# Gated delta stage: the second gate's split and products moved, and VectorE alone makes both triangles

## The edit

The unit squares (`eye`) of each lane are laid behind the copy of its query-key scores, instead of all four ahead of the four copies. The first side block's last three products go ahead of the last lane's first transposes. The second side block's split into high and low moves to level 0 (ScalarE) and to the middle of level 2 (VectorE); its products move from eight pieces of three to one run of 18 in level 3, three behind the last level and three ahead of the last lane's second solve. The copy of the first side block goes from level 2 to level 0, and the copy of the second from ahead of the first new values to the end of ScalarE's trip. VectorE's weighing of the scores goes from levels 1 to 4 to levels 1, 3, 4 and 5. Both triangles of each lane are made by VectorE, one lane behind the last predicated copies, where GpSimd made one of them; TensorE waits for the last lane's predicated copy ahead of the first solve.

```diff
+    WEIGHED_AT = (1, 3, 4, 5)
 # ScalarE
                 for u in U:
+                    act.wait_ge(kq_done[u], i + 1)
+                    kk = whole(u).rearrange("p (c a n) -> p c a n", c=2, a=2)
+                    act.activation(both(vn[u]), kk[:, :, 1, :], ACT.Copy).then_inc(qk_copied[u], 1)
                     hold(act, m, out_done[u], i + 1)
                     act.activation(invs[u][:, :, :], pair(sq(m, "eye")), ACT.Copy).then_inc(eye_laid[u], 1)
-                for u in U:
-                    act.wait_ge(kq_done[u], i + 1)
-                    kk = ...
-                    act.activation(both(vn[u]), kk[:, :, 1, :], ACT.Copy).then_inc(qk_copied[u], 1)
...
-                    if lv == 2:
-                        side.high(act, i, 1)
-                        side.copy(act, i, 0)
-                side.copy(act, i, 1)
+                    if lv == 0:
+                        side.copy(act, i, 0)
+                        side.high(act, i, 1)
...
                     last.then_inc(vn_done[u], 1)
+                side.copy(act, i, 1)
 # GpSimd
-                for u in U:
-                    pool.wait_ge(inv_done[u], (i + 1) * (NL + 1))
-                    pool.wait_ge(y_copied[u], (i + 1) * NL)
-                    pool.wait_ge(p_done[u], (i + 1) * NL)
-                    pool.tensor_tensor(invt[u][:, 2:4, :], invs[u][:, :, :], pair(sq(m, "ge")), ALU.mult).then_inc(split_done[u], 1)
 # VectorE
+            def triangles(i, u):
+                dve.wait_ge(inv_done[u], (i + 1) * (NL + 1))
+                dve.tensor_tensor(invt[u][:, 0:2, :], invs[u][:, :, :], pair(sq(m, "le")), ALU.mult)
+                dve.wait_ge(y_copied[u], (i + 1) * NL)
+                dve.tensor_tensor(invt[u][:, 2:4, :], invs[u][:, :, :], pair(sq(m, "ge")), ALU.mult).then_inc(split_done[u], 1)
...
-                    for u in U:
-                        if u == lv - 1:
+                    if lv == 2:
+                        side.low(dve, i, 1)
+                    if lv in WEIGHED_AT:
+                        u = WEIGHED_AT.index(lv)
...
                         dve.copy_predicated(invs[u][:, :, :], level(LEVELS[lv]), part4(u)).then_inc(inv_done[u], 1)
-                    if lv == 2:
-                        side.low(dve, i, 1)
-                for u in U:
-                    dve.wait_ge(inv_done[u], (i + 1) * (NL + 1))
-                    dve.tensor_tensor(invt[u][:, 0:2, :], invs[u][:, :, :], pair(sq(m, "le")), ALU.mult).then_inc(split_done[u], 1)
+                        if lv == NL - 1 and u:
+                            triangles(i, u - 1)
+                triangles(i, LAST)
 # TensorE
                 for lv in range(NL):
                     for u in U:
+                        if lv == 0 and u == LAST:
+                            side.pe(pe, i, 0, AHEAD, 3 * KT)
                         pe.wait_ge(inv_done[u], i * (NL + 1) + (lv + 1))
...
-                    if lv == 0:
-                        side.pe(pe, i, 0, AHEAD, 3 * KT)
-                    if lv > 3:
-                        side.pe(pe, i, 1, 9 * (lv - 3) - 3, 9 * (lv - 3))
+                    if lv == 3:
+                        side.pe(pe, i, 1, 0, 18)
...
-                    if lv > 2:
-                        side.pe(pe, i, 1, 9 * (lv - 3), 9 * (lv - 3) + 3)
...
-                    if lv > 2:
-                        side.pe(pe, i, 1, 9 * (lv - 3) + 3, 9 * (lv - 3) + 6)
+                side.pe(pe, i, 1, 18, 21)
                 for u in U:
-                    pe.wait_ge(split_done[u], i * 2 + 2)
+                    if u == 0:
+                        pe.wait_ge(inv_done[LAST], (i + 1) * (NL + 1))
+                    pe.wait_ge(split_done[u], i + 1)
...
                 for u in U:
+                    if u == LAST:
+                        side.pe(pe, i, 1, 21, 24)
                     pe.wait_ge(z_done[u], i + 1)
```

More of the change, by code:

```diff
@@ L1010, in _ @@
                 for u in U:
-                    hold(act, m, out_done[u], i + 1)
-                    act.activation(invs[u][:, :, :], pair(sq(m, "eye")), ACT.Copy).then_inc(eye_laid[u], 1)
-                for u in U:
                     act.wait_ge(kq_done[u], i + 1)
@@ L1017, in _ @@
                     act.activation(both(vn[u]), kk[:, :, 1, :], ACT.Copy).then_inc(qk_copied[u], 1)
+                    hold(act, m, out_done[u], i + 1)
+                    act.activation(invs[u][:, :, :], pair(sq(m, "eye")), ACT.Copy).then_inc(eye_laid[u], 1)
                 for u in U:
@@ L1103, in _ @@
                         dve.tensor_tensor(first_part[u][:, :, :], both(whole4(u)), pair(halves[:, lv, :]), ALU.mult).then_inc(first_done[u], 1)
-                    for u in U:
-                        if u == lv - 1:
[L1106 to L1109, removed]
+                    if lv == 2:
+                        side.low(dve, i, 1)
+                    if lv in WEIGHED_AT:
+                        u = WEIGHED_AT.index(lv)
+                        for d in range(2):
+                            q = qk[u][:, 2 * d:2 * d + 2, :]
+                            last = dve.tensor_tensor(q, q, both(vn[u]), ALU.mult)
+                        last.then_inc(weighed[u], 1)
                     for u in U:
@@ L1121, in _ @@
                         for w in U:
-                            dve.wait_ge(split_done[w], i * 2 + 2)
+                            dve.wait_ge(split_done[w], i + 1)
                     dve.wait_ge(ks_done[u], i + 2)
```

## The program it belongs to

```python
a_low = jnp.where(strict, jnp.einsum('bhnid,bhnjd->bhnij', kb, k) * gam, 0.0)
t_inv = triangular_solve(a_low + eye, eye, lower=True, unit_diagonal=True)
u = t_inv @ vb
w = t_inv @ (kb * jnp.exp(dec)[..., None])
qk = jnp.einsum('bhnid,bhnjd->bhnij', q, k) * gam
...
def step(s, inp):
    v_new = u_c - w_c @ s
    o = qd_c @ s + qk_c @ v_new
    s = s * last_c + kd_c.T @ v_new
```

## Where the time went without the edit

| what | us |
|---|---|
| median of 3 runs | 2316.82 |
| the profiled execution's own time | 2313.99 |
| its span | 2312.2 |
| TensorE busy over the span | 2249.9 (97%) |
| TensorE busy from 500 to 520 us, inside the stage | 18.89 of 20 |
| VectorE, ScalarE, GpSimd busy there | 14.17, 7.63, 9.70 |
| TensorE waiting in one trip, 515 to 572 us, longest waits | 1.66 (L1167), 1.11 (L1176), 0.61 (L1196) |
| starts of two neighbouring side products (L755) in an unbroken run | 556.98 and 557.21 |
| three side products between two groups of other products, first start to next group | 517.94 to 518.71 |
| triangle by VectorE (L1117) and by GpSimd (L1075), mean of one | 0.822 and 0.821 |
| mask by VectorE (L1103): 4 in a row | 1.41 |
| first load of the next stage | 680.63 |

### Its profile

The page is one execution under the profiler, slowest core; times in us unless marked ns, Lnnn a source line. Parts: engine busy times, 40 slices in busy tenths (PEclk is TensorE's granted clock), DMA queues, the critical chain, the costliest instruction groups (busy, mean ns, idle before and its releaser), DMA issues.

```text
span 2312.2 us, 31014 instructions
## 1 busy us (share of the span) xinstructions
PE 2249.9 (97%) x10876; PEld 1876.1 (81%) x10876; DVE 1483.5 (64%) x3495; ACT 910.4 (39%) x1449; POOL 1106.9 (48%) x890
## 2 busy tenths in 40 slices
PE   8999899899989999999999999999999999999998
PEld 6787788788878888888888888888888888888886
DVE  4544566566655344058888888884239887878783
ACT  6454465344434333243333333333323233333343
POOL 3433232444424333326666666666627665555510
PEclk9999999999999999999999999999999999999999
DMA  4222011223444333224444444446579999999940
GB/s 169 88 76 85 17 55 46 94 102 103 136 173 168 108 107 128 73 73 150 146 142 150 142 145 150 140 147 215 172 236 344 388 371 360 345 364 344 364 174 37
DMA packets 160321, 394.71 MB, mean 171 GB/s; under 512 B 27376, under 2 KB 93168, under 8 KB 149872
## 3 DMA queue, kind: packets, MB, share of 16 engines
q1 hardware_dynamic: 125424, 326.32, 40.8%
q0 software_dynamic: 34816, 67.41, 7.9%
HBM read 328.45 MB, written 65.21 MB: 170 GB/s over the span
## 4 chain that ended last, share of the span: by engine, by line
PE 69%; DVE 1%; ACT 1%; DMA 0%; issue 0%; DVEq 0%
PE ps L1317 13%; PE ps L180 11%; PE ps L182 11%; PE ps L181 11%; PE ps L2380 8%; PE ps L2379 8%; PE ps L2378 8%; PE ps L1651 1%; PE ps L2430 1%; PE ps L1400 0%; PE ps L2408 0%; ACT ffn_norm_scaled_sb L1542 0%; DMA merge_slots_sb<-w_gates 0%; DVE h_sb L1360 0%; PE ps L1584 0%
## 5 line engine op out<-in xcount | busy, mean ns | idle before, releaser
L1899 POOL DMA_INDIRECT g_dense<-up_gates_summed_sb,up_gate_at_sb x384 | 421.0, 1096 | 260.1 <-issue 216.3
L180 PE MATMUL ps<-n_high_sb,up_u_high_sb 128*128 128x512 f32 x1024 | 398.4, 389 | 0.0
L182 PE MATMUL ps<-n_high_sb,up_u_low_sb 128*128 128x512 f32 x1024 | 398.4, 389 | 0.0
L181 PE MATMUL ps<-n_low_sb,up_u_high_sb 128*128 128x512 f32 x1024 | 398.3, 389 | 0.0
L2378 PE MATMUL ps<-down_v_high_sb,down_w_high_sb 128*128 128x512 f32 x768 | 298.8, 389 | 0.0
L2380 PE MATMUL ps<-down_v_high_sb,down_w_low_sb 128*128 128x512 f32 x768 | 298.8, 389 | 0.0
L2379 PE MATMUL ps<-down_v_low_sb,down_w_high_sb 128*128 128x512 f32 x768 | 298.8, 389 | 0.0
L2298 ACT ACTIVATE down_v_high_sb<-down_v_sb 128x1024 fp32r<-128x1024 f32 x120 | 125.8, 1048 | 311.9 <-PE ps L2380 303.5
L1742 DVE TENSOR_TENSOR up_u_low_sb<-up_u_sb,up_u_high_sb 128x1024 fp32r<-128x1024 f32 x128 | 156.5, 1224 | 143.4 <-ACT up_u_high_sb L1918 142.7
L1930 ACT ACTIVATE up_gelu_sb<-ps 128x512 f32<-128x512 f32 x128 | 76.5, 598 | 407.6 <-PE ps L182 407.5
L2120 POOL DMA_INDIRECT expert_rows_sb<-expert_v,chosen_expert_sb x128 | 153.6, 1200 | 159.9 <-DVE h_sb L2170 60.3
(11 more groups left out here) (352 smaller groups left out, 4619.6 us busy)
## 6 DMA issues: line engine op xcount, KB each, us to landing
up_u_sb<-expert_u SPq DMA_DIRECT2D x128, 512.0 KB, 3.9
down_v_sb<-expert_v SPq DMA_DIRECT2D x32, 2048.0 KB, 11.9
a_dense<-up_gelu_sb SPq DMA_DIRECT2D x128, 256.0 KB, 2.2
g_dense<-nought_sb SPq DMA_DIRECT2D x8, 3072.0 KB, 10.8
down_gelu_sb<-a_dense SPq DMA_DIRECT2D x32, 768.0 KB, 4.8
down_gates_sb<-g_dense SPq DMA_DIRECT2D x32, 768.0 KB, 6.3
w_slots_sb<-w_conv SPq DMA_DIRECT2D x19, 1024.0 KB, 4.8
query_slots_sb<-peer_query SPq DMA_DIRECT2D x8, 1024.0 KB, 6.3
```

The source lines that it names most:

```text
L180: pe.matmul(out, ah, bh, start=k == 0, stop=False)
L181: pe.matmul(out, ah, bl, start=False, stop=False)
L182: last = pe.matmul(out, al, bh, start=False, stop=k == n - 1)
L1899: pool.indirect_dma_start(cells, at, summed[:, tt, k:k + 1], None).then_inc(stored[tt], 16)
```

## Timing with the edit

The edit hardly moved the run time (+0.22%).

The changed kernel takes 2321.41 us (median of 20 runs, 2319.39 to 2324.57), the kernel before 2316.84 us (20 runs, 2313.70 to 2320.06): a ratio of 1.0022, 95% interval 1.0015 to 1.0028. It is 4.6 us slower.

The account below looks back on a forecast made before the run. TensorE was taken to bound the stage; about 2.5 us won per trip, 10 us in four, less about 8 us lost once at the stage's end, net about 2 us faster: 2315 us, range 2309 to 2321.

Parts of the forecast that it names:

- a way to 2321 us: Bare levels 4 and 5 and moved ScalarE work leave small waits: 1 us a trip won, 8 us lost at end.
- The late clear: At the stage's end: the last clearing transfer goes out near 677 us behind the moved copy; about 8 us lost once.
- Triangles and last copies: End of levels: VectorE's eight masks, about 0.33 us each, behind its copies end about as before; 0.1 us gained at most.
- Levels 3 to 5: Copies to copies, 19.84 us becomes 18.6: three bare levels 14.46 us plus 18 side products 4.1 us; 1.3 us less.
- The start of the levels: Last lane's first transposes: side products fill about half the 1.66 us wait, VectorE starts about 0.9 us sooner; 1.6 us less.
- Side products ahead of the last solve: Three side products stand ahead of the last solve, where only 0.32 us was idle: 0.45 us lost per trip.

## Review

### Why the prediction was wrong

The forecast was 2315 us, 2 us faster than before, as the difference of 10 us won in four trips and 8 us lost once at the stage's end. The measured time was 2321.4 us. The loss came as forecast; the gain in the trips did not. The main cause of the slowdown is that the stage's end waits about 8 us for a late clearing transfer, while GpSimd, rid of its triangles, disturbs VectorE and takes back most of what the trips won. With the last clear issued early the kernel took 2314.8 us, with GpSimd held back 2315.6 us, with both 2306.8 us, against 2321.4 us for the change as it is and 2316.9 us before. From the stage's first load to its last output the traces show 266.1 us before, 265.4 us with the change and 264.0 us with the early clear alone, but 258.1 us with GpSimd held back and 258.6 us with both: the trips won 1 to 2 us where about 8 us were there.

The prediction also named a way to 2321 us: new small waits in the levels, with 1 us won in each trip. The time came out almost at that number, but not in that way; that is luck.

- **The late clear: right.** The prediction said that the second side block's copy, moved behind the last new values, would send out the last 3 MB clear near 677 us, and that the stage would wait about 8 us for it. It went out at 676.71 us, and the next stage began 9.75 us behind the last output instead of 1.48 us: 8.27 us. The kernel before with this copy moved alone paid 8.25 us there, and issuing the clear ahead of the copy brought the gap back to 1.74 us.
- **Triangles and last copies: wrong, and this is the step that failed.** The prediction priced VectorE's triangles at 0.33 us each in a row, as masks that read PSUM, and took the end of the levels as 0.1 us better. It did not ask what GpSimd does once its triangle is taken away: in the second trip it starts the next trip's steps at 529.90 us instead of 536.34 us, and so runs them beside VectorE's last copies and triangles. A triangle then takes up to 0.83 us instead of 0.42 us. The kernel before held a sign of it: there VectorE's and GpSimd's triangles ran side by side and took 0.82 us each. TensorE now waits for the last lane's copy, which stands behind two lanes' triangles (no run took this wait out). It waits 2.30 us instead of the 1.13 us that it waits with GpSimd held back, and behind the longer wait its granted clock averages 0.57 for 4 us, a mix of its two levels of 1.2 and 2.4 GHz. From the first of the last copies to the end of the next group of products the two effects cost 2.34 us (7.20 + 2.31 us against 5.38 + 1.79 us). With GpSimd's steps held behind the triangles, and nothing else altered, the three trips that have a next one were rid of this cost, and the stage took 7.3 us less, from its first load to its last output. So held, the step came out as forecast: 5.38 us from the first of the last copies to the products of the new values, against 5.54 us before. The Trainium skill, "SBUF — State Buffer", section "Who interferes with whom", states that a VectorE instruction with two SBUF inputs and a GpSimd instruction that reads SBUF exclude each other. The trace agrees: the triangles have two SBUF inputs and take up to twice as long, while the predicated copies, which read PSUM for one of theirs, stay at 0.43 us between them.
- **Levels 3 to 5: right.** 1.3 us less was forecast from bare levels of 4.82 us and a run of 18 side products; 1.39 us was measured, and the bare levels took 4.82 us each. The danger that the prediction named, new small waits in these levels, did not come.
- **The start of the levels: right in direction, sized too large.** 1.6 us less was forecast; from the score products to the first level's copies it became 14.15 us instead of 14.57 us, 0.42 us. VectorE did begin 0.84 us earlier behind the score products (1.67 instead of 2.51 us, in the third trip). But its first lane's subtraction then fell into GpSimd's masks of the scores, which last until 558.16 us, and took 1.39 us (557.06 to 558.45) where it took 0.42 us before, starting at 556.72 us just as GpSimd ended (556.67 us). The last lane's matrix was therefore ready 0.13 us later behind the score products (10.68 instead of 10.55 us to the start of its last step), and only the three side products moved ahead won time, 0.55 us. This is read from the two traces; no run isolated it.
- **Side products ahead of the last solve: small, sized too large.** 0.45 us lost was forecast, 0.11 us measured (2.69 against 2.58 us).

The sum per trip by these terms is -0.42 for the start, -1.39 for levels 3 to 5, +1.66 from the first of the last copies to the products of the new values (7.20 against 5.54 us), +0.52 for those products (2.31 against 1.79 us) and +0.11 for the last solve: +0.48 us. The trace has 65.02 us against 64.55 us from first-level copy to first-level copy. With GpSimd held back it is 62.64 us, 1.9 us won where 2.5 us was forecast. One thing stays open: the profiled pair differs by 7.9 us, the medians by 4.6 us. The runs of one kernel scatter over 4 to 7.5 us, and even the time from the next stage's first load to the end ranged from 1631.2 to 1635.3 us among the six profiled kernels, though none of them changes the program there.

### What to carry to other kernels

When work is taken off an engine, ask what that engine will start instead and what it will then run beside; here a freed GpSimd cost some 7 of the 8 us that the change could have won in its trips, and one wait, holding its next work back, returned them. When an instruction is moved later, follow everything that hangs on its semaphore to the end of the stage: a 3 MB transfer that SyncE's program issues behind it moved with it, and of the eight such transfers only the last, with nothing left to run beside it, was paid for. A trip of a loop that lacks the next trip's work is a free control: here one trace showed the disturbed times in three trips and the undisturbed ones in the last.

### What the runs showed that was not expected

A wait of 2.3 us of TensorE, in three of the changed kernel's four trips, was followed by about 4 us at a reduced granted clock, with a mean of 0.57 in the second trip; waits of 1.13 us at the same place left it at 1.00. So 1.17 us more of waiting cost 2.34 us in all. Nor is the length of one wait all that counts: in the kernel before with the second side block's copy moved late and nothing else, the clock fell in one trip to a mean of 0.66 over 5 us, behind waits of 0.22 us and 1.66 us. In the trips on either side of it, waits of 0.19 and 0.23 us with 1.66 us behind them left the clock at 1.00. What makes the difference is open.
